# Two decoder blocks on one core: the state space's norm as a diagonal, and tile 2's decays moved into the last gate block

**Profile.** The page is one execution under the profiler, slowest core; times in us unless marked ns, Lnnn a source line. Parts: engine busy times, 40 slices in busy tenths (PEclk is TensorE's granted clock), DMA queues, the critical chain, the costliest instruction groups (busy, mean ns, idle before and its releaser), DMA issues.

```text
span 1831.7 us, 27073 instructions
## 1 busy us (share of the span) xinstructions
PE 1812.3 (99%) x9226; PEld 1534.4 (84%) x9226; DVE 1498.9 (82%) x1848; ACT 1260.8 (69%) x1647; POOL 113.4 (6%) x214
## 2 busy tenths in 40 slices
PE   9999999999999999999999999999999999999998
PEld 7888888888888899888888888888888888888886
DVE  6686777778666788586899999989999999999998
ACT  5645565556445576665778778787787777777876
POOL 2040040000000000140100000000000000000100
PEclk9999999999999999999999999999999999999999
DMA  9424468554555455515899999999999999999994
GB/s 331 158 94 138 166 217 319 183 197 142 189 184 181 161 189 184 176 41 179 316 399 351 405 376 372 396 348 413 381 361 402 353 399 381 364 406 373 375 412 180
DMA packets 239643, 512.48 MB, mean 280 GB/s; under 512 B 11036, under 2 KB 58490, under 8 KB 239498
## 3 DMA queue, kind: packets, MB, share of 16 engines
q1 hardware_dynamic: 235634, 493.08, 73.9%
q0 software_dynamic: 3808, 18.38, 2.5%
q10 hardware_dynamic: 144, 0.26, 0.0%
HBM read 505.38 MB, written 12.07 MB: 282 GB/s over the span
## 4 chain that ended last, share of the span: by engine, by line
PE 94%; DVE 3%; ACT 1%; issue 1%; DMA 0%; POOL 0%; SPq 0%; DVEq 0%; ACTq 0%; POOLq 0%
PE ps L261 25%; PE ps L263 25%; PE ps L262 25%; PE ps L2417 9%; PE ps L2420 4%; PE ps L2696 1%; DVE w_lo L254 1%; PE ps L2239 1%; PE ps L2594 1%; PE ps L2676 0%; PE ps L2162 0%; PE ps L2183 0%; PE ps L2551 0%; ACT w_hi L245 0%; PE ps L2665 0%
## 5 line engine op out<-in xcount | busy, mean ns | idle before, releaser
L254 DVE TENSOR_TENSOR w_lo<-raw,w_hi 128x1024 fp32r<-128x1024 f32 x938 | 1103.2, 1225 | 133.9 <-ACT w_hi L245 133.0
L245 ACT ACTIVATE w_hi<-raw 128x1024 fp32r<-128x1024 f32 x938 | 942.1, 1056 | 247.2 <-PE ps L263 235.8
L261 PE MATMUL ps<-w_hi,a 128*128 128x512 f32 (+1 forms) x1216 | 480.7, 395 | 1.6 <-DVE w_lo L254 0.9
L263 PE MATMUL ps<-w_hi,a 128*128 128x512 f32 (+1 forms) x1216 | 472.8, 389 | 0.0
L262 PE MATMUL ps<-w_lo,a 128*128 128x512 f32 (+1 forms) x1216 | 471.8, 388 | 0.0
L261 PE MATMUL ps<-w_hi,a_hi 128*128 128x512 f32 (+1 forms) x720 | 280.5, 390 | 1.5 <-DVE a_lo L1599 0.6
L263 PE MATMUL ps<-w_hi,a_lo 128*128 128x512 f32 (+1 forms) x720 | 278.7, 387 | 0.0
L262 PE MATMUL ps<-w_lo,a_hi 128*128 128x512 f32 (+1 forms) x720 | 278.6, 387 | 0.0
L261 PEld LDWEIGHTS ps<-w_hi,a 128*128 128x128 f32 x1216 | 228.4, 188 | 49.1 <-DVE w_lo L254 2.1
L263 PEld LDWEIGHTS ps<-w_hi,a 128*128 128x128 f32 x1216 | 228.2, 188 | 48.1
L262 PEld LDWEIGHTS ps<-w_lo,a 128*128 128x128 f32 x1216 | 228.6, 188 | 44.3
(11 more groups left out here) (382 smaller groups left out, 1421.0 us busy)
## 6 DMA issues: line engine op xcount, KB each, us to landing
raw<-in_moe_w_gate_dram SPq DMA_DIRECT2D x112, 1024.0 KB, 6.7
raw<-in_moe_w_up_dram SPq DMA_DIRECT2D x112, 1024.0 KB, 7.0
raw<-in_moe_w_down_dram SPq DMA_DIRECT2D x112, 1024.0 KB, 5.7
raw<-in_ssd_w_in_dram SPq DMA_DIRECT2D x24, 1024.0 KB, 5.0
raw<-in_w_ffn_in_dram SPq DMA_DIRECT2D x22, 1024.0 KB, 5.0
raw<-in_w_in_dram SPq DMA_DIRECT2D x21, 1024.0 KB, 6.3
raw<-in_w_ffn_out_dram SPq DMA_DIRECT2D x11, 1024.0 KB, 5.0
raw<-in_dense_w_gate_dram SPq DMA_DIRECT2D x11, 1024.0 KB, 5.2
```

Source lines behind the costliest of these rows:

```text
L245: nc.scalar.activation(w_hi[:, u % SPL, part], raw[:, u % RAW, part], ACT.Copy).then_inc(hi_done, 1)
L254: last = nc.vector.tensor_tensor(w_lo[:, u % SPL, part], raw[:, u % RAW, part], w_hi[:, u % SPL, part].bitcast(F32), ALU.subtract)
L261: nc.tensor.matmul(o, lh, rh, start=start, stop=False, skip_group_check=True)
L263: return nc.tensor.matmul(o, ll, rh, start=False, stop=stop, skip_group_check=True)
```

**Timings so far.**

| what | us |
|---|---|
| median of three runs | 1833.2 |
| the profiled execution, whole | 1833.37 |
| its span | 1831.7 |
| TensorE busy in the span | 1812.3 (99%) |
| VectorE busy | 1498.9 (82%) |
| ScalarE busy | 1260.8 (69%) |
| GpSimd busy | 113.4 (6%) |

**Task.**

```python
def rmsnorm_2(x, w, eps=NORM_EPS):
    xf = x.astype(jnp.float32)
    y = xf * lax.rsqrt(jnp.mean(xf * xf, axis=-1, keepdims=True) + eps)
    return (y * w.astype(jnp.float32)).astype(x.dtype)

# ssd_mixer: h is the normed x
zxbcdt = jnp.einsum('bld,de->ble', h, w_in)         # gates z, inputs xbc, 32 step sizes dt
...
# ssd_scan, one chunk of 128 tokens
acs = jnp.cumsum(dt_c * a, axis=1)
decay = jnp.exp(jnp.where(causal, acs[:, :, None] - acs[:, None, :], -jnp.inf))
cb = jnp.einsum('bign,bjgn->bijg', c_c, b_c)
w = cb[..., None] * decay * dt_c[:, None]
y_diag = jnp.einsum('bijgr,bjgrp->bigrp', w, x_c)
y_off = jnp.einsum('bign,bgrpn->bigrp', c_c, state) * jnp.exp(acs)[..., None]
```

**Patch.** Three edits, in the code of ScalarE, VectorE and TensorE:

- Of the unit `dt` only its 256 loaded columns are split: two ScalarE instructions of 128 columns, one VectorE instruction of 256 (`split_dt_hi`, `split_dt_lo`).
- The norm ahead of the state space. VectorE splits only the first half of the next unit ahead of the update, the second half between the two tiles' factors. ScalarE squares tile 1 by halves, and the two sums meet in the root's bias. VectorE scales the identity by a tile's factor (`row_factor`, a diagonal of 128 x 128) in place of the row, and TensorE multiplies the chunks of `x` by this diagonal (`turn_scaled_pe`) in place of transposing chunks of `h`.
- The segment products of tile 2 run between the halves of the last gate block, the decays of tile 2 ahead of the last gate; in the loop TensorE's segment products and ScalarE's decays are those of tile k + 3. VectorE's loop and all waits stay.

```diff
+        def split_dt_hi(act):
+            u = UNIT["dt"]
+            act.wait_ge(raw_full[u % RAW], 16 * (u // RAW + 1))
+            act.wait_ge(unit_used, u - SPL + 1)
+            for part in (slice(0, DC * NH // 2), slice(DC * NH // 2, DC * NH)):
+                nc.scalar.activation(w_hi[:, u % SPL, part], raw[:, u % RAW, part], ACT.Copy).then_inc(hi_done, 1)
+        def split_dt_lo(dve):
+            u, part = UNIT["dt"], slice(0, DC * NH)
+            dve.wait_ge(hi_done, 2 * u + 2)
+            nc.vector.tensor_tensor(w_lo[:, u % SPL, part], raw[:, u % RAW, part], w_hi[:, u % SPL, part].bitcast(F32),
+                                    ALU.subtract).then_inc(lo_done, 1)
...
-        def turn_norm_pe(pe, name, done):
+        def turn_scaled_pe(pe, name, done):
             for t in range(T):
-                pe.wait_ge(h_ready, T * SCALED.index(name) + t + 1)
+                pe.wait_ge(f_diag, 3 + t)
                 for b in range(4):
                     for c in (b, b + 4):
-                        last = nc.tensor.transpose(turn_at(name, c)[:, t * P:(t + 1) * P], h[:, t, c * P:(c + 1) * P], ident)
+                        last = nc.tensor.matmul(turn_at(name, c)[:, t * P:(t + 1) * P], x[:, t, c * P:(c + 1) * P], f_dg[:, t, :],
+                                                start=(t == 0 and c < 4), stop=True, skip_group_check=True)
                     if t == T - 1:
                         last.then_inc(done, 1)
...
# ScalarE, into the state space
-                norm_act(act, "ssd", C)
+                sqrt_table(act)
+                act.wait_ge(x_new, UPD["ffn1"] - 2)
+                C.link(nc.scalar.activation(junk, x[:, 0, :], ACT.Square, accum_out=ss[:, 0:1]))
+                act.wait_ge(x_new, UPD["ffn1"] - 1)
+                C.link(nc.scalar.activation(junk[:, low], x[:, 1, low], ACT.Square, accum_out=fin_ss[0][:, 1:2]))
+                nc.scalar.activation(sd[:, 0:1], ss[:, 0:1], ACT.Sqrt, scale=1.0 / D, bias=EPS).then_inc(sq_sum, 1)
+                C.link(nc.scalar.activation(fin_bias[:, 1:2], fin_ss[0][:, 1:2], ACT.Identity, scale=1.0 / D, bias=EPS))
+                act.wait_ge(x_new, UPD["ffn1"])
+                C.link(nc.scalar.activation(junk[:, high], x[:, 1, high], ACT.Square, accum_out=fin_ss[1][:, 1:2]))
+                nc.scalar.activation(sd[:, 1:2], fin_ss[1][:, 1:2], ACT.Sqrt, scale=1.0 / D,
+                                     bias=fin_bias[:, 1:2]).then_inc(sq_sum, 1)
...
# VectorE, at the end of the second feed-forward and into the state space
+                        if u + 4 == UNIT["dt"]:
+                            split_dt_lo(dve)
+                            split_lo(dve, u + 5, 0, (0,))
+                            continue
...
-                norm_dve(dve, "ssd", C)
+                def row_factor(t):
+                    dve.wait_ge(sq_sum, T * NORMS.index("ssd") + t + 1)
+                    C.link(nc.vector.reciprocal(rstd[:, t:t + 1], sd[:, t:t + 1]))
+                    nc.vector.tensor_scalar(f_dg[:, t, :], ident, rstd[:, t:t + 1], None, ALU.mult).then_inc(f_diag, 1)
...
+                row_factor(0)
+                split_lo(dve, u_last + 2, 0, (1,))
+                row_factor(1)
...
# ScalarE, scan
                 split_hi(act, O0 + 1)
+                decays(2)
                 z_out(3)
...
-                    if k + 2 < 2 * NG:
-                        decays(k + 2)
+                    if k + 3 < 2 * NG:
+                        decays(k + 3)
...
# TensorE, scan
-                mm_rows(pe, Z0 + 6, ps[6:8])
+                mm_rows(pe, Z0 + 6, ps[6:8], halves=(0,))
+                tile_weights(2)
+                mm_rows(pe, Z0 + 6, ps[6:8], halves=(1,))
...
-                    if k + 2 < 2 * NG:
-                        tile_weights(k + 2)
+                    if k + 3 < 2 * NG:
+                        tile_weights(k + 3)
                     tile_output(k)
```

More of the change, by code:

```diff
@@ L341, in sqrt_table @@
             nc.scalar.activation(stat[:, 6:7], ident[:, 0:1], ACT.Sqrt)
-        SCALED = ["pool", "ssd", "moe"]
+        SCALED = ["pool", "moe"]
         NORMS = ["mix", "ffn0", "pool", "ffn1", "ssd", "moe", "final"]
@@ L1161, in ffn @@
                     else:
-                        split_hi(act, u + 4)
+                        if u + 4 == UNIT["dt"]:
+                            split_dt_hi(act)
+                        else:
+                            split_hi(act, u + 4)
                         silu(j)
@@ L1744, in ffn @@
                         split_lo(dve, u + 5)
-                if f == 1:
-                    update(u0 + 32, 5, 4, True)
             if level >= 1:
@@ L1768, in _ @@
                 D0, X0, Z0, O0 = UNIT["dt"], UNIT["xbc"], UNIT["z"], UNIT["sout"]
-                norm_dve(dve, "ssd", C)
+                def row_factor(t):
+                    dve.wait_ge(sq_sum, T * NORMS.index("ssd") + t + 1)
+                    C.link(nc.vector.reciprocal(rstd[:, t:t + 1], sd[:, t:t + 1]))
+                    nc.vector.tensor_scalar(f_dg[:, t, :], ident, rstd[:, t:t + 1], None, ALU.mult).then_inc(f_diag, 1)
+                u_last = UNIT["ffn1"] + 32
+                for t, half in ((0, 0), (0, 1), (1, 0), (1, 1)):
+                    at = slice(half * 512, (half + 1) * 512)
+                    if t == 0 and half == 0:
+                        dve.wait_ge(tile_done, 5)
+                    elif t and half == 0:
+                        dve.wait_ge(half_done, 4)
+                    elif t:
+                        dve.wait_ge(unit_used, used(u_last))
+                    nc.vector.scalar_tensor_tensor(x[:, t, at], ps[4 + 2 * t + half][:, :], rstd[:, t:t + 1],
+                                                   x[:, t, at], ALU.mult, ALU.add).then_inc(x_new, 1)
+                row_factor(0)
+                split_lo(dve, u_last + 2, 0, (1,))
+                row_factor(1)
                 turn_gain_dve(dve, "ssd", chunks_of(a0_hi), chunks_of(a0_lo), DC, lambda c: V_SSD + c)
@@ L2510, in _ @@
                 busy(0, 14)
-                turn_norm_pe(pe, "ssd", turned)
+                turn_scaled_pe(pe, "ssd", turned)
                 pe.wait_ge(lo_done, D0 + 1)
```

**Estimate beforehand.** TensorE was taken to bound the kernel, with 94% of the chain of waits. The terms 0.6 + 2.6 = +3.2 us gave 1836.4 us, own spread 1835.4 to 1837.4, range 1833.4 to 1839.0.

**Outcome.** New time over old: 1.0019, so close to no change.

The changed kernel takes **1836.86 us** (median of 17 runs, 1835.95 to 1838.58); the kernel before, measured beside it, 1833.38 us (17 runs, 1833.08 to 1834.50). The ratio is 1.0019, with a 95% interval of 1.0013 to 1.0026: 3.5 us slower, and even the shortest of the changed kernel's runs is longer than the longest of the kernel before. The forecast was 1836.4 us.

What follows compares the result with a forecast made beforehand.

Steps and rivals of the forecast that it cites:

- Part 1: Step sizes' unit: splitting 256 columns in place of 2048 saves idle time only; nothing gained, nothing lost.
- Part 2: Norm ahead of the state space: TensorE's turn by diagonal products becomes last; +0.6 us, bounds -0.3 and +0.9.
- The twin's price: Pooling block's same-shaped eight float32 products take sixteen instructions, 2.05 us; so 0.236 us a product in the norm's turn.
- Part 3: State-space scan: tile 2's early decays and the loop three tiles ahead cost +2.6 us, bounds -1.3 and +4.9.
- the chain: Scan loop, odd output to next: accumulation, weighting, segment products, output; 4.67 us for two tiles against 4.03.
- the stall: TensorE's 1.28 us wait at 782.85, behind ScalarE's table load and exponentials; forecast to move to tile 5, not vanish.
- The balance ahead of the loop: Before the scan loop: TensorE has one set less left but is 0.66 us later; balance zero.
- the loop hides the chain: Rival, scan loop: VectorE's weighting comes in time and part 3 costs nothing; 1833.8 us, or 1832.5; chance 0.17.
- The collision: Rival, scan loop: VectorE's gate product and GpSimd's skip product exclude each other; 2.3 us more, 1838.7 us; chance 0.20.
- The turn at a transpose's price: Rival, norm: the diagonal product costs only a transpose's time; part 2 is -0.3, sum 1835.5 us; chance 0.08.
- The clock: Rival: TensorE's clock falls to its lower level, or the products cost far more; above 1839 us; chance 0.03.

Runs made afterwards that it cites:

- the norm alone: The changed kernel with the scan's four edits undone, so step-size split and norm edits only, against the kernel before: 1833.86 us against 1833.58, ratio 1.0001.
- the scan alone: The kernel before with only tile 2's early segment products and decays and the loop three tiles ahead: 1836.96 us against 1833.58, ratio 1.0020.

**Why the prediction was right, and where it was off.**

**Part 1** was put at nothing, and the split alone measures nothing (0.17 us less, inside its interval).

**Part 2** was right in its steps. With the 0.42 us of this execution's later start taken off, tile 1's turn, the 17th of the 32 instructions, starts at 629.74 (630.16 in the trace), as forecast; the residual update starts at 623.69, 0.70 us earlier, as forecast, and its last quarter still waits for TensorE. The first chunk of ScalarE comes at 630.39, forecast 630.49. So it is 0.30 us at the first step-size product and 0.47 at the input products, in place of 0.40 and 0.61; the timed runs of the norm alone say 0.3. The term was a little too large: the 0.75 us between turn and first chunk was taken from the pooling block, here it was 0.65 (630.39 behind 629.74).
The twin's price held: 32 instructions in 3.84 us are 0.24 us for a product, and the trace shows two instructions a product, each about as long as a transpose. The Trainium skill (FP8 and Floating Point Precision, TensorE Precision Notes) gives four passes for true float32. This trace agrees if a pass is priced by the rounded products ahead of the fillers: three of them, of 512 columns each, lie between 625.95 and 626.63, so 0.057 us for 128 columns, and four of these are 0.23 us (an estimate). What failed is the forecast's estimate of 0.44 us, which took the 0.11 us of a transpose for one pass.

**Part 3** was right in its mechanism and nearly in its size. With 0.88 us taken off for the later start of the scan, the stalled set starts at 783.53 (forecast 783.5, at tile 5), the next one at 785.71 (785.7), the pace is 4.64 us (4.67), and the last weighting starts at 809.78 (809.8 or 809.9). The traces give 2.8 us where 2.6 was forecast. The missing 0.2 lies behind the last weighting, where the forecast let everything follow as before: from there to the first product behind the scan it is 5.25 us (810.66 to 815.91), before 5.01 (807.23 to 812.24). TensorE now waits there 0.28 us for GpSimd at the last state product (810.93), which it did not before. The gate product moved out of the chain and the copies put into it show that the chain is what sets the pace, and the early table load shows that the stall had the cause named. The balance ahead of the loop is as forecast too: one set less is left to do, and TensorE goes on 0.68 us later (783.53, before 782.85). What the forecast didn't say is that this balance belongs to the loop three tiles ahead alone: with the loop two ahead the same move of tile 2's decays removes the stall and is worth 0.8 us by the trace and 1.0 by the median.

**The sum** owes something to luck: the norm came out 0.13 us under its term and the scan 0.2 over, and the two misses nearly cancel.

**The rivals.** That the loop hides the chain was wrong: the waits are there, 0.43 us each. (The forecast said 0.64; the rows count an output's run-out as busy, and the difference in pace, 0.61, is what counts.) The collision was wrong: in the changed kernel GpSimd's skip product begins well ahead of the gate product and no gate product between 785 and 812 us is doubled:

```profile
794.19 0.61 POOL L715 TENSOR_TENSOR arena<-arena,rowv 128x256 f32<-128x256 f32 x1
...
794.70 0.43 DVE L1908 TENSOR_TENSOR arena<-arena 128x256 f32<-128x256 f32 x1
```

Here 0.51 us lie between the two starts (forecast 0.38, 1.30 less 0.92), and by the records only 0.1 us of overlap is left. The turn at a transpose's price was wrong by the 32 instructions.

The clock was the rival that was priced wrongly. It was given 0.03 and a time above 1839, on the argument that the granted clock was 1.00 in a stretch with 4.72 of 6 us busy. That stretch holds one wait; the changed kernel has a second one behind it. If the longer runs are those in which the clock falls, as the one trace of the scan alone suggests, it falls in about a quarter of the changed kernel's runs, not in all or none, and costs 1.6 us, not over 2.5: 1838.3 to 1838.6 in four of 17. It would also explain why the timed runs show a little more than the traces. Without those four the changed kernel's median is 1836.69, 3.3 us over before; without its four the scan alone stands at 1836.39, 2.8 us over before, the same as in its trace. The forecast of 3.2 us was for executions at the upper level, and read so it holds to 0.1 us.

**What to carry to other kernels.**

Issuing an engine's work further ahead helps only as far as the engine that frees its buffers is ahead too: follow one buffer once around, add the steps that follow from each other, and compare with the busy engine's own work in that time. (Whether weighting a tile sooner on VectorE would let three tiles ahead pay was not tried.) A stall that a table load sets is moved with the work in front of it; fetching the table where the engine is idle removed it here with one instruction. And on TensorE a wait may cost more than its length: in one trace here the clock fell right behind the second of two waits, so look at the granted clock of single stretches where runs of one kernel fall into two groups.

**What the hardware showed unexpectedly.**

- The granted clock fell to 0.50 right behind the second of two waits (1.16 us up to 783.72, 0.42 us up to 785.89) and cost 1.63 us, in one execution and not in another of the same kernel. A mean clock of 0.997 in place of 0.999 is all that the whole span shows of it.
- VectorE's copy of 128x256 float32 onto itself costs 0.20 us to the next instruction, while a product of two such operands costs 0.34 (789.55 to 789.89).
- GpSimd's product (0.61 us) and VectorE's gate product beside it: where VectorE's started 0.51 us after GpSimd's it took 0.43 us. The doubled ones of before (0.87) had a GpSimd product just begun.
